# A gated-attention encoder block on eight cores: output projection and first normalisation by token tile, in another order

## The diff under test

Three up units (U_UP to U_UP + 2) get places of their own in the area `big`, and the last output unit (U_UP - 1) one in `qk_area`. ScalarE splits these four between the root mean squares of GLA and the copies of the turned GLA heads; GpSimd follows. TensorE projects the attention half of tile 2, half 0, between and behind the turned heads; then finishes tiles 0 and 1, turns tile 0, projects on with tile 2, turns tile 1, and finishes tile 2 half 1. VectorE makes the low parts of tile 0 and tile 1 ahead of tile 2's normalisation; both statistics of tile 2 come behind its second residual. The high and low parts of the turned tiles now lie in two areas, so an edge column is masked by two instructions instead of one. `by_halves`, `three_pass`, `measure_half` and `load_w` are as before.

```diff
-        w_late = cut(mid_r, 0, KC - SLOTS, 2, D)
+        w_late = cut(mid_r, 0, KC - SLOTS - 1, 2, D)
+        w_last = cut(qk_area_r, 0, 2, D)
+        w_first = [cut(big_r, i, 2, D) for i in (2560, 2560 + 2 * D, 2 * KC * W - D)]
-        x1t = cut(mid_r, 0, 2, KC, M)
+        x1t = [cut(vg_area_r, 0, KC, M), cut(mid_r, MID - KC * M, KC, M)]
...
                 act.wait_ge(wk_scaled, n + 1)
             act.wait_ge(raw_in[n % RAW], 16 * (n // RAW + 1))
-            if U_OUT + SLOTS <= n < U_UP:
+            if U_UP - 1 <= n < U_UP + len(w_first):
+                act.wait_ge(o_done, GLA_H)
+            elif U_OUT + SLOTS <= n < U_UP:
                 for side in range(2):
                     act.wait_ge(pv_done[side], NP)
             else:
-                prior = n - SLOTS if n < U_OUT + SLOTS or n >= U_UP + SLOTS else n - KC
+                prior = n - SLOTS if n < U_OUT + SLOTS or n >= U_UP + len(w_first) + SLOTS else n - KC
+                if U_UP + SLOTS <= n < U_UP + len(w_first) + SLOTS:
+                    prior = n - KC - SLOTS
                 need(act, w_used, prior - NPAIR + 1)
             act.activation(w_of(n)[0], raw_of(n), ACT.Copy).then_inc(w_hi, 1)
 
...
                 sp.dma_start(x1[0:TILE[t], t, :], xln_own[own_cols(t), :]).then_inc(xln_in, 16)
-            load_w(U_UP + RAW)
+            for n in range(U_UP + RAW, U_UP + 2 * RAW):
+                load_w(n)
             sp.wait_ge(normed, 2 * NTILE)
             load_gains(a["ln2_g"], a["ln2_b"])
-            for n in range(U_UP + RAW + 1, NUNIT):
+            for n in range(U_UP + 2 * RAW, NUNIT):
                 load_w(n)
             for t in range(NTILE):
                 for half in range(2):
...
-            for n in range(U_OUT + SLOTS, U_UP):
+            for n in range(U_OUT + SLOTS, U_UP - 1):
                 split_hi(act, n)
 
             act.wait_ge(o_done, GLA_H)
...
+            for n in range(U_UP - 1, U_UP + len(w_first)):
+                split_hi(act, n)
             for h in range(GLA_H):
                 act.wait_ge(o_turned, h + 1)
                 act.activation(mix[:, 0, h, :], ps[:, OT_BANK[h], 0:M], ACT.Copy).then_inc(o_hi, 1)
 
 
-            for n in range(U_UP, U_UP + SLOTS):
-                split_hi(act, n)
-            for t in range(NTILE - 1):
-                root(NX + t, TILE[t])
-            act.wait_ge(w_used, U_UP - NPAIR)
-            for t in range(NTILE):
-                if t == 1:
-                    root(NX + NTILE - 1, TILE[NTILE - 1])
+            def turn_x1_hi(t):
                 for half in range(2):
                     act.wait_ge(x1_turned, 2 * t + half + 1)
                     src = ps[:, X1_BANK[t] + half, 0:4 * TILE[t]].rearrange("p (k n) -> p k n", k=4)
-                    act.activation(x1t[:, 0, 4 * half:4 * half + 4, own_cols(t)], src, ACT.Copy).then_inc(x1_hi, 1)
+                    act.activation(x1t[0][:, 4 * half:4 * half + 4, own_cols(t)], src, ACT.Copy).then_inc(x1_hi, 1)
+
+            root(NX, TILE[0])
+            turn_x1_hi(0)
+            root(NX + 1, TILE[1])
+            turn_x1_hi(1)
+            root(NX + 2, TILE[2])
+            turn_x1_hi(2)
...
 
                 L, rows = NX + k * NTILE + t, TILE[t]
-                i, tile = L % SRING, x1[0:rows, t, :]
+                tile = x1[0:rows, t, :]
                 for half in range(2):
                     residual(t, half, done, units, banks, added_by)
                     if t == NTILE - 1:
                         dve.wait_ge(added_by, 2 * t + half + 1)
                         measure_half(L, tile, rows, half)
-                if t < NTILE - 1:
+                normalise(t, added_by, k, measured_already=t == NTILE - 1)
+
+            def normalise(t, added_by, k, measured_already=False):
+
+                L, rows = NX + k * NTILE + t, TILE[t]
+                i, tile = L % SRING, x1[0:rows, t, :]
+                if not measured_already:
                     for half in range(2):
                         dve.wait_ge(added_by, 2 * t + half + 1)
                         measure_half(L, tile, rows, half)
...
-                    dve.tensor_tensor(x1t[:, 1, kcs, own_cols(t)], src, x1t[:, 0, kcs, own_cols(t)].bitcast(F32),
+                    dve.tensor_tensor(x1t[1][:, kcs, own_cols(t)], src, x1t[0][:, kcs, own_cols(t)].bitcast(F32),
                                       ALU.subtract).then_inc(x1_lo, 1)
 
-            for t in range(NTILE):
-                sum_and_normalise(t, mixed, U_UP, OUT_BANK, added, 0)
-            for t in range(NTILE):
-                x1_lo_parts(t)
-
+            def mask_end(i, col):
+                for part in x1t:
+                    ends = part[:, :, col:col + 1]
+                    ins = dve.tensor_scalar(ends, ends.bitcast(F32), edges[:, i:i + 1], None, ALU.mult)
+                ins.then_inc(masked, 1)
+
+            sum_and_normalise(0, mixed, U_UP, OUT_BANK, added, 0)
+            sum_and_normalise(1, mixed, U_UP, OUT_BANK, added, 0)
+            x1_lo_parts(0)
+            dve.wait_ge(x1_lo, 2)
+            mask_end(0, 0)
+            residual(2, 0, mixed, U_UP, OUT_BANK, added)
+            x1_lo_parts(1)
+            residual(2, 1, mixed, U_UP, OUT_BANK, added)
+            normalise(2, added, 0)
+            x1_lo_parts(2)
             dve.wait_ge(x1_lo, 2 * NTILE)
-            for i, col in enumerate((0, M - 1)):
-                ends = x1t[:, :, :, col:col + 1]
-                dve.tensor_scalar(ends, ends.bitcast(F32), edges[:, i:i + 1], None, ALU.mult).then_inc(masked, 1)
+            mask_end(1, M - 1)
 
 
             def convolve(j):
...
-            for col in (0, M - 1):
-                some = ident[:, 0:2 * FC].rearrange("p (i f n) -> p i f n", i=2, n=1)
-                dve.tensor_scalar(hid[:, :, :, col:col + 1], some, 0.0, None, ALU.mult).then_inc(set_done, 1)
             for fc in range(FC):
+                if fc == 4:
+                    for col in (0, M - 1):
+                        some = ident[:, 0:2 * FC].rearrange("p (i f n) -> p i f n", i=2, n=1)
+                        dve.tensor_scalar(hid[:, :, :, col:col + 1], some, 0.0, None, ALU.mult).then_inc(set_done, 1)
...
             pe.wait_ge(o_normed, GLA_H)
             for h in range(GLA_H):
+                if h == 2:
+                    project(2, 0, 0)
+                    project(2, 0, 1)
                 need(pe, o_lo, h - 1)
                 for t in range(NTILE):
                     rows = TILE[t]
                     mm = pe.transpose(ps[:, OT_BANK[h], own_cols(t)], o[0:rows, t, h * DV:(h + 1) * DV], ident[0:rows, 0:rows])
                 mm.then_inc(o_turned, 1)
-            for i in range(SLOTS):
-                for half in range(2):
-                    project(2, half, i)
-            pe.wait_ge(o_lo, GLA_H)
-            for t in range(NTILE):
-                for half in range(2):
-                    for i in range(SLOTS, KC):
-                        project(t, half, i)
-
-            for t in range(NTILE):
+            def project_rest(t, half):
+                for i in range(SLOTS, KC):
+                    project(t, half, i)
+
+            def turn_x1(t):
                 rows = TILE[t]
                 for half in range(2):
                     pe.wait_ge(normed, 2 * t + half + 1)
...
                                           ident[0:rows, 0:rows])
                     mm.then_inc(x1_turned, 1)
 
+            project(2, 0, 2)
+            project(2, 0, 3)
+            pe.wait_ge(o_lo, GLA_H)
+            for t in range(2):
+                for half in range(2):
+                    project_rest(t, half)
+            turn_x1(0)
+            for i in range(SLOTS):
+                project(2, 1, i)
+            project_rest(2, 0)
+            turn_x1(1)
+            project_rest(2, 1)
+
+            turn_x1(2)
+            pe.wait_ge(x1_lo, 6)
             pe.wait_ge(masked, 2)
             for j in range(2 * FC):
                 w = unit(U_UP + j)
                 need(pe, tap_done, j - 7)
                 for kc in range(KC):
-                    mm = three_pass(pe, ps[:, j % 8, 0:M], by_kc(w, kc), pair_of(x1t, kc), kc == 0, kc == KC - 1)
+                    mm = three_pass(pe, ps[:, j % 8, 0:M], by_kc(w, kc), tuple(part[:, kc, :] for part in x1t), kc == 0, kc == KC - 1)
                 mm.then_inc(w_used, 1)
 
             pe.wait_ge(set_done, 5)

...
```

More of the change, by code:

```diff
@@ L139, in encoder @@
         kx_area = sb("kx_area", [P, 4640])
-        qk_area = sb("qk_area", [P, 2 * GLA_H * M])
+        with ExitStack() as sooner:
+            qk_area = sooner.enter_context(nc.sbuf_tensor("qk_area", [P, 2 * GLA_H * M], F32))
+        qk_area_r = sb("qk_area_r", [P, 2 * GLA_H * M], F32R)
         with ExitStack() as sooner:
@@ L242, in encoder @@
         k_tok = gains[:].rearrange("p i n -> p (i n)")[:, 0:NTILE * GLA_H * P].rearrange("p (t n) -> p t n", t=NTILE)
-        w_late = cut(mid_r, 0, KC - SLOTS, 2, D)
+        w_late = cut(mid_r, 0, KC - SLOTS - 1, 2, D)
```

(13 more changed lines are left out.)

## What the kernel has to compute

```python
def encoder_trunk(x, ...):
    x = layer_norm(x, ln_in_g, ln_in_b)
    for l in range(DEPTH):
        proj = x @ w_in[l]
        ...
        o_gla = gla_mixer(gq, gk, gv, gg, glr, ...)
        o_na = neighbourhood_attention(nq, nk, nv, na_rpb[l])
        mix = jnp.concatenate([o_gla, o_na], axis=-1) @ w_out[l]
        x = layer_norm(DEEPNORM_ALPHA * x + mix, ln1_g[l], ln1_b[l])
        f = conv_gated_mlp(x, w_up[l], conv_w[l], conv_b[l], w_down[l])
        x = layer_norm(DEEPNORM_ALPHA * x + f, ln2_g[l], ln2_b[l])
    return x
```

## The kernel as it stood

| | |
|---|---|
| time, median of 3 runs | 717.33 us (703.02 to 721.11) |
| profiled execution, its own time | 703.45 us |
| its span, slowest core (7) | 701.4 us |
| spans of the 8 cores | 696.9 to 701.4 us |
| TensorE busy | 661.8 us (94%) |
| VectorE, ScalarE, GpSimd busy | 358.5, 334.0, 351.7 us |
| TensorE on the chain that ended last | 84% |
| mean granted TensorE clock, cores 0 to 3 and 4 to 7 | 0.991 and 0.989 |

### Its profile

How to read it: one execution, slowest core, us unless ns; L and a number is a source line. 1 busy time by engine, 2 the same in 40 slices (tenths; PEclk the granted TensorE clock), 3 DMA queues, 4 the chain that set the end, 5 groups by cost and what they waited for, 6 DMA issues and landing times.

```text
span 701.4 us, 9887 instructions; the slowest of 8 cores (696.9 to 701.4 us)
## 1 busy us (share of the span) xinstructions
PE 661.8 (94%) x3906; PEld 566.0 (81%) x3906; DVE 358.5 (51%) x573; ACT 334.0 (48%) x595; POOL 351.7 (50%) x163
## 2 busy tenths in 40 slices
PE   2999999999999999998889996999999999999995
PEld 2778877898879998775666776999999999877763
DVE  4778995797139000017872255666666666200017
ACT  3667768643274433247773422554554554522210
POOL 1357598858242643200008050677677777655540
PEclk9999999999999999999999997999999999999998
DMA  8943200526312223307424305334434434443302
GB/s 222 271 142 81 80 1 2 171 92 175 117 61 91 90 75 107 102 1 232 143 74 151 111 30 148 121 122 142 155 125 141 157 123 140 136 144 121 120 31 80
DMA packets 25262, 81.11 MB, mean 116 GB/s; under 512 B 3469, under 2 KB 4190, under 8 KB 25218
## 3 DMA queue, kind: packets, MB, share of 16 engines
q1 hardware_dynamic: 24886, 80.21, 37.2%
q10 hardware_dynamic: 332, 0.29, 0.2%
HBM read 76.27 MB, written 2.81 MB: 113 GB/s over the span
## 4 chain that ended last, share of the span: by engine, by line
PE 84%; DVE 5%; ACT 4%; issue 3%; DMA 2%; POOLq 0%; POOL 0%; SPq 0%; DVEq 0%; ACTq 0%
PE ps L110 25%; PE ps L112 24%; PE ps L111 24%; PE ps L1416 2%; ACT big L876 2%; DVE stats L987 1%; PE ps L1425 1%; PE ps L1426 1%; PE ps L1757 1%; PE ps L1450 1%; ACT big L885 1%; DMA big<-in_x_remote 1%; PE ps L1762 1%; DMA kx_area<-in_bias 1%; PE ps L1687 1%
## 5 line engine op out<-in xcount | busy, mean ns | idle before, releaser
L433 POOL TENSOR_TENSOR w_split<-w_raw,w_split 128x1024 fp32r<-128x1024 f32 x94 | 230.9, 2461 | 216.9 <-ACT w_split L426 216.9
L426 ACT ACTIVATE w_split<-w_raw 128x1024 fp32r<-128x1024 f32 x94 | 99.1, 1054 | 98.1 <-PE ps L112 95.1
L110 PE MATMUL ps<-mid_r,w_split 128*128 128x344 f32 x352 | 113.7, 323 | 2.8 <-DVE mid_r L1367 2.8
L111 PE MATMUL ps<-mid_r,w_split 128*128 128x344 f32 x352 | 113.3, 322 | 0.0
L112 PE MATMUL ps<-mid_r,w_split 128*128 128x344 f32 x352 | 113.1, 321 | 0.0
L110 PE MATMUL ps<-w_split,big_r 128*128 128x512 f32 (+2 forms) x260 | 103.8, 399 | 2.1 <-POOL w_split L433 1.6
L112 PE MATMUL ps<-w_split,big_r 128*128 128x512 f32 (+2 forms) x260 | 102.4, 394 | 0.0
L111 PE MATMUL ps<-w_split,big_r 128*128 128x512 f32 (+2 forms) x260 | 102.2, 393 | 0.0
L110 PEld LDWEIGHTS ps<-mid_r,w_split 128*128 128x128 f32 x352 | 67.0, 190 | 3.1 <-DVE mid_r L1367 3.1
L111 PEld LDWEIGHTS ps<-mid_r,w_split 128*128 128x128 f32 x352 | 67.0, 190 | 0.0
L112 PEld LDWEIGHTS ps<-mid_r,w_split 128*128 128x128 f32 x352 | 67.0, 190 | 0.0
(11 more groups left out here) (213 smaller groups left out, 1301.3 us busy)
## 6 DMA issues: line engine op xcount, KB each, us to landing
w_raw<-in_w_units SPq DMA_DIRECT2D x100, 512.0 KB, 3.9
big<-in_x_remote SPq DMA_DIRECT2D x9, 448.0 KB
kx_area<-in_bias SPq DMA_DIRECT2D x12, 304.0 KB, 3.7
qk_area<-in_bias SPq DMA_DIRECT2D x12, 304.0 KB, 3.3
w_split_x<-in_x_window SPq DMA_DIRECT2D x6, 512.0 KB, 14.9
vg_area<-in_x_remote SPq DMA_DIRECT2D x6, 448.0 KB
qk_area<-vg_area SPq DMA_DIRECT2D x4, 344.0 KB, 5.2
gains<-in_ln_g SPq DMA_DIRECT2D x2, 512.0 KB, 6.2
```

The costliest lines, as they stand in the source:

```text
L110: pe.matmul(out, lh, rh, start=first, stop=False)
L111: pe.matmul(out, lh, rl, start=False, stop=False)
L426: act.activation(w_of(n)[0], raw_of(n), ACT.Copy).then_inc(w_hi, 1)
L433: pool.tensor_tensor(lo, raw_of(n), hi.bitcast(F32), ALU.subtract).then_inc(w_lo, 1)
```

## Measured

Change in run time: +0.35%.

The changed kernel takes 705.64 us (median of 22 runs) against 704.61 us for the kernel before in as many runs; the ratio is 1.0035, with a 95% interval of 1.0026 to 1.0044, or 2.5 us slower (1.8 to 3.1; 0.0035 x 704). Both medians are over all 22 runs, while the ratio leaves out the longer ones (717 us and more, the 717.33 us that was the median of the first three among them), in which some cores had a lower clock, as the clocks recorded with the changed kernel's runs show.

The account below looks back on a forecast made before the run. The prediction took TensorE, 94% busy, to bound the kernel. A loss of 0.5 us at the end against 0.80 us of idle time won back, with the clock's cost unchanged, gave about 0.3 us less: 717.0 us, range 700 to 721.

Parts of the forecast that it names:

- The product work put between the turned heads wins back the 0.80 us of idle time before the third head: Turned GLA heads on TensorE: projection matmuls placed between them fill the idle time before the third head, gaining 0.80 us.
- strongest way to slower: ScalarE's early splits, last waiting on GpSimd, delay head copies and residual loads 3 us; longer gap costs 2 us clock: 722 us.
- the units split early bring nothing to the up stage: Up stage: it doesn't wait for weights, so three units split early bring nothing there.
- The end loses 0.5 us: Last projection to first up product: 7.5 us where it was 7.0, so this end loses 0.5 us.
- The four low parts: Tiles 0 and 1, before the up products: some 2.2 of 3.34 us leave the end, counted as a gain of 1.3.
- The clock costs the same again: The 9 us behind the gap: granted clock 0.66, gap about as long, same cost expected, 2 us either way.
- The level, 717.0 us: Whole kernel: predicted time 717.0 us, about 0.3 us less than before, range 700 to 721.

## Looking back

### Why the prediction was right in its range and wrong in its direction

The prediction was 717.0 us, within 700 to 721, and about 0.3 us less than before; measured were 705.64 us and 2.5 us more.

**Main cause.** The change is slower for two reasons, and each was shown by taking it away alone. On four of the eight cores ScalarE's split of the third early up unit (the last of the four early splits) waits 5.5 to 5.7 us for its raw unit while the copies of the turned heads stand behind it; with that split moved behind the copies the ratio to the kernel before fell from 1.0035 to 0.9998. And the low parts of the turned tiles begin 8 bytes past a multiple of 32 in their area, which stretches the up projection from 161.7 to 162.5 us; with them on a multiple of 64 bytes, and nothing else changed, the ratio was 1.0011. With both taken away it was 0.9985 (0.9973 to 0.9996).

- *The product work put between the turned heads wins back the 0.80 us of idle time before the third head.* This is the step that failed, on the cores that set the time, because the sum put nothing down for ScalarE's four early splits. The split for which no raw unit had arrived stood in ScalarE's order ahead of copies that TensorE needed. On cores 0, 3, 4 and 7 the first head to the third took 3.4 to 3.7 us instead of 1.55, so the third head came 1.9 to 2.2 us later for 1.4 us of projection done in between (6 matmuls of 0.23 us): a loss of 0.5 to 0.8. On the other four cores it came 0.45 us later (2.0 against 1.55) for the same 1.4 us, a gain of 0.95. The time is that of the slowest core, and in each pair of cores the waiting one is the later one. The prediction named this wait as its strongest way to slower, at 3 us for the splits and 2 us of clock, and left it out of the sum, where it said only that the units split early bring nothing to the up stage. With that split moved behind the copies, the stretch from the first head to the first up product became 1.5 to 1.8 us shorter than on the waiting cores, and no extra cost of the clock showed. A hint of the price was there: in the profile before, a unit's load took 3.3 to 3.9 us from issue to landing (medians of cores 0, 1 and 7), and the place for this one becomes free only when GpSimd has made the low part before it.
- *The end loses 0.5 us: 7.5 us from the last projection to the first up product where it had been 7.0.* Right: on core 0 the last projection ends at 425.2 (429.52 less 4.32 idle) and the up projection starts at 432.60, 7.4 us. The four low parts did leave the end, and both statistics of tile 2 now stand in it; what each is worth by itself was not measured.
- *The clock costs the same again.* Right on the mean: from the first up product to the first tap (ScalarE's first step of the convolution), where the lower clock shows, pass 6.23 us before and 6.27 after (mean of eight cores; single cores lie between 5.6 and 6.9 before, 5.8 and 6.7 after). With both causes removed and the same 4.3 us gap it was 6.01.
- *A term that was missing.* This is the second fault of the sum: nothing in it was set down for the new addresses of the high and low parts: 0.87 us on every core. The diff shows the offset `MID - KC * M` = 6170 elements; the profile before has no row that would give its price.
- *The level, 717.0 us,* was the median of three runs that reached from 703.02 to 721.11. Over 22 runs the kernel before has a median of 704.61, near the 703.45 of its profiled execution. The range held because it reached down to 700; the value put in it lay 11 us too high.

The parts account for most of the measured loss. On a waiting core the first turned head to the first up product takes 34.3 to 34.6 us less 33.5 before, 0.8 to 1.1 us up to the first up product, and 0.87 in the up projection make 1.7 to 2.0, which reaches the lower end of the 1.8 to 3.1 us measured. What the rest up to 2.5 us is stays open. Three of the 17 runs in the ratio took 707.4 to 708.0 us where the others took 704.4 to 705.8, and no profile shows what was longer in them.

### What to carry to other kernels

An engine that works in program order should not be given early work whose data may not be there, ahead of small copies that the busiest engine waits for: put the early work behind them, or take only the part whose buffer is already full. Here three of the four early splits held nothing up, and the fourth cost more (1.5 to 1.8 us) than the reordering gained up to the first up product (0.65 us, measured with the fourth split moved and the low parts on a multiple of 64). When a change moves an operand, look at its start address beside its order: an offset like "size minus what is needed" put every third matmul of the longest stage off a boundary here, and no wait in the profile shows it, only the pace. And where cores differ, work out the sum for the slowest one.

### What the runs showed of the hardware that was not expected

- A moving operand of 344 columns of fp32 whose start lies 8 bytes past a multiple of 32, counted from its area's start, cost 2.5 to 3.0 ns more for each matmul than one on a multiple of 32: 472.5 against 470.0 ns for three passes with one of them off, 161.68 against 164.83 us for 44 units with all three off. Which multiple is needed was not tried; odd blocks of the kernel before stand 32 bytes past a multiple of 64, and no run has all of them on 64.
- The Trainium skill, "TensorE: Matmul & The Clock Gate", section "Wait — 56ns, not 53.3ns?", gives N / 2.4 GHz and about 2.5 ns from start to start, an estimate of 145.8 ns for 344 columns. This case's traces have 156.7 ns (470.0 / 3) at the full granted clock even at the better addresses; the measurement decides.
- The wait for the third unit fell on exactly one core of each pair 0 and 1, 2 and 3, 4 and 5, 6 and 7, and always on the one that had come later to that point by its own span: cores 0, 3, 4, 7 in the changed kernel, cores 1, 3, 4, 7 with the low part moved. On core 0 the load took 4.8 us from its issue at 394.87 to the split at 399.69; on core 1 the split began 3.3 us after GpSimd had freed the place at 390.77. On all eight cores of the changed kernel this time from the free place to the split is 4.8 to 5.1 us on the waiting cores and 3.3 to 3.4 on the others. Core 1 had issued three loads of tokens from 391.23 and begun on three of units at 393.15, ahead of core 0's load if the two spans began together, which no trace shows. That the two hinder each other fits, but no run took the one core's loads away, so it is argued and not shown.
- The Trainium skill, "HBM Reference", section "Specifications (TRN2)", says that the two cores of a pair share the bandwidth of their memory. The waits by pairs agree with that rule, with 5.4 to 6.4 us on the later core against 3.8 to 4.0 on the earlier (the changed kernel and the one with the low part moved); they don't prove it.
